# Two heads of a gated recurrence taken through their levels together, in a two-block transformer kernel

**Profiler page.** One profiled execution on the slowest core, in us unless ns is written; L12 is line 12 of the kernel. 1 busy time (PEld: TensorE's weight loads), 2 busy tenths in 40 slices (PEclk: granted clock), 3 DMA queues, 4 the chain that ended last, 5 costly groups with the idle time before them and its releaser, 6 DMA issues.

```text
span 3031.0 us, 39410 instructions
## 1 busy us (share of the span) xinstructions
PE 3004.4 (99%) x14942; PEld 2432.5 (80%) x14942; DVE 1421.2 (47%) x2161; ACT 723.0 (24%) x1430; POOL 2181.2 (72%) x2524
## 2 busy tenths in 40 slices
PE   9999999999999999999999999999999999999998
PEld 7776777888888888887788888888888877888887
DVE  5468556777156422476732212622213767422214
ACT  3433222222021100344411101311103444211003
POOL 6665668988788877754487777877777554877775
PEclk9999999999999999999999999999999999999999
DMA  5322223333333332322133333333333221333332
GB/s 164 78 68 63 76 80 91 98 98 98 98 101 101 100 98 95 94 59 60 56 100 96 97 104 97 91 97 98 98 97 98 64 55 52 102 98 98 104 98 84
DMA packets 468149, 272.90 MB, mean 90 GB/s; under 512 B 21064, under 2 KB 463056, under 8 KB 467960
## 3 DMA queue, kind: packets, MB, share of 16 engines
q1 hardware_dynamic: 466632, 267.75, 29.9%
q10 hardware_dynamic: 1328, 2.64, 0.3%
HBM read 268.21 MB, written 2.12 MB: 89 GB/s over the span
## 4 chain that ended last, share of the span: by engine, by line
PE 87%; DVE 3%; ACT 2%; issue 0%; DVEq 0%; ACTq 0%
PE bank L712 17%; PE bank L713 17%; PE bank L721 17%; PE bank L1240 7%; PE bank L1241 7%; PE bank L1248 7%; PE bank L834 1%; PE bank L842 1%; PE bank L835 1%; PE bank L759 1%; PE bank L760 1%; DVE arena L2380 1%; PE bank L764 1%; PE bank L860 1%; PE bank L1093 1%; PE bank L869 1%
## 5 line engine op out<-in xcount | busy, mean ns | idle before, releaser
L669 POOL TENSOR_TENSOR wl<-raw,wh 128x256 fp32r<-128x256 f32 x2016 | 1621.2, 835 | 278.4 <-PE bank L721 181.2
L662 POOL TENSOR_SCALAR wh<-raw 128x1024 fp32r<-128x1024 f32 x504 | 563.6, 1118 | 550.8 <-PE bank L713 171.6
L712 PE MATMUL bank<-xh,wh 128*128 128x512 f32 x1552 | 610.7, 393 | 0.0
L713 PE MATMUL bank<-xl,wh 128*128 128x512 f32 x1552 | 604.3, 389 | 0.0
L2380 DVE TENSOR_TENSOR arena<-bank,nrm 128x512 f32<-128x512 f32 (+1 forms) x237 | 152.6, 683 | 542.9 <-PE bank L721 541.4
L721 PE MATMUL bank<-xh,wl 128*128 128x512 f32 x1552 | 390.7, 391 | 0.0
L2380 DVE TENSOR_TENSOR arena<-arena 128x512 f32<-128x512 f32 (+1 forms) x372 | 335.7, 908 | 52.7 <-ACT arena L2062 11.7
L712 PEld LDWEIGHTS bank<-xh,wh 128*128 128x128 f32 x1552 | 291.8, 188 | 62.8 <-issue 1.4
L721 PEld LDWEIGHTS bank<-xh,wl 128*128 128x128 f32 x1552 | 289.9, 188 | 64.6 <-issue 4.6
L713 PEld LDWEIGHTS bank<-xl,wh 128*128 128x128 f32 x1552 | 291.4, 188 | 60.3 <-issue 1.2
L712 PE MATMUL bank<-arena_rounded,wh 128*128 128x512 f32 x816 | 319.0, 391 | 1.0 <-DVE arena L2380 1.0
(11 more groups left out here) (371 smaller groups left out, 4123.0 us busy)
## 6 DMA issues: line engine op xcount, KB each, us to landing
raw<-in_ffn_w_gate SPq DMA_DIRECT2D x176, 256.0 KB, 3.1
raw<-in_ffn_w_up SPq DMA_DIRECT2D x176, 256.0 KB, 3.1
raw<-in_ffn_w_down SPq DMA_DIRECT2D x176, 256.0 KB, 2.9
raw<-in_w_in SPq DMA_DIRECT2D x158, 256.0 KB, 3.1
raw<-in_w_up SPq DMA_DIRECT2D x88, 256.0 KB, 3.1
raw<-in_w_gate SPq DMA_DIRECT2D x64, 256.0 KB, 3.0
raw<-in_w_out SPq DMA_DIRECT2D x48, 256.0 KB, 3.0
raw<-in_w_down SPq DMA_DIRECT2D x44, 256.0 KB, 2.9
```

The source lines that it names most:

```text
L662: pool.tensor_scalar(wh[:, s, :], raw[:, s, :], 1.0, 0.0, ALU.mult, ALU.add).then_inc(split, 1)
L669: ins = pool.tensor_tensor(wl[:, s, c], raw[:, s, c], wh[:, s, c].bitcast(F32), ALU.subtract)
L712: pe.matmul(psum, cols(wh, i), xhi, start=(i == 0), stop=False)
L713: ins = pe.matmul(psum, cols(wh, i), xlo, start=False, stop=False)
```

**Starting point.**

| | us |
|---|---|
| median of 3 runs | 3032.52 |
| the profiled execution, its own time | 3032.6 |
| its span in the trace | 3031.0 |
| TensorE matmul busy | 3004.4 (99%) |
| TensorE weight load busy | 2432.5 (80%) |
| VectorE busy | 1421.2 (47%) |
| ScalarE busy | 723.0 (24%) |
| GpSimd busy | 2181.2 (72%) |
| in the 50 us from 1300 on (first layer's recurrence): TensorE busy | 50.00 |
| the same 50 us: VectorE busy | 42.09 |
| the same 50 us: ScalarE busy | 21.88 |
| in the 50 us from 1350 on: TensorE busy | 48.03 |
| the same 50 us: VectorE busy | 33.05 |

**Reference program.**

```python
def hgrn2_mixer(q, f, i, g, lb, norm_g):
    forget = lb + (1.0 - lb) * jax.nn.sigmoid(f.astype(f32))
    log_f = jnp.log(forget)
    k = 1.0 - forget
    ...
    def step(state, inp):
        qt, kt, vt, gt = inp
        b = jnp.cumsum(gt, axis=2)
        diff = jnp.where(causal, b[:, :, :, None, :] - b[:, :, None, :, :], -jnp.inf)
        scores = jnp.einsum('bhtk,bhtsk,bhsk->bhts', qt, jnp.exp(diff), kt)
        o = (jnp.einsum('bhts,bhsv->bhtv', scores, vt)
             + jnp.einsum('bhtk,bhkv->bhtv', qt * jnp.exp(b), state))
        b_last = b[:, :, -1:, :]
        new_state = (jnp.exp(b_last[:, :, 0, :])[..., None] * state
                     + jnp.einsum('bhsk,bhsv->bhkv', kt * jnp.exp(b_last - b), vt))
        return new_state, o
```

**Modification.** The two heads of a pair go through the units together, so a layer has 14 steps in place of 28. `distances`, `exps` and `scaled_pair` work on two heads in one instruction (1024 elements a partition in place of 512) and hold one copy of their results in place of two. Each head of the pair has a PSUM bank of its own, which must be read before the next step. `recurrence_out` runs once for a pair, and its products alternate between the two heads. The grains between steps come from a list, `FILL`. The queries and keys of the third head of another mixer move into the space of `op_hi` and `op_lo`.

```diff
-UNITS = NH * UNIT_LEVELS
+STEPS = NH // 2 * UNIT_LEVELS
+FILL = [4, 3, 4, 3, 4, 3, 4, 3, 4, 2, 2, 2, 1, 0]
...
             def level(n):
-                hh, lv = divmod(n, UNIT_LEVELS)
-                j = hh * DIAGONAL + lv
-                o = SC[n % 2]
+                c, lv = divmod(n, UNIT_LEVELS)
...
-                if n >= 2:
-                    pe.wait_ge(*T.at("lvl_used", n - 2, l))
...
+                for x in range(2):
+                    hh = 2 * c + x
+                    if n:
+                        pe.wait_ge(*T.at("lvl_used", n - 1, x, l))
+                    kk, qq = (hK[:, x, :], hQ[:, x, :]) if lv < DIAGONAL else (hk[:, hh, :], hq[:, hh, :])
+                    for i in range(TT):
+                        a, b = i * P, i * P + P
+                        if lv == 0:
+                            ins = pe.matmul(SC[x][0:64, a + 64:b], kk[:, a:a + 64], qq[:, a + 64:b], start=True, stop=True)
+                        else:
+                            for t in (a, a + 64):
+                                ins = pe.matmul(SC[x][t - a:t - a + 64, t:t + 64], kk[:, t:t + 64], qq[:, t:t + 64],
+                                                start=True, stop=True)
+                    ins.then_inc(*T.up("lvl", n, x, l))
...
-            def recurrence_out(hh):
+            def recurrence_out(c):
...
                 for i in range(TT):
                     t = slice(i * P, i * P + P)
-                    ins = pe.matmul(OB[r:r + HD, t], hi[:, i, hh * HD:hh * HD + HD], scT[:, hh % 2, t], start=True,
-                                    stop=(i == 0))
-                    if i:
-                        ins = pe.matmul(OB[r:r + HD, t], hstate[:, hh % 2, i - 1, :], qd[:, hh % 2, t], start=False,
+                    for x in range(2):
+                        hh = 2 * c + x
+                        ins = pe.matmul(OB[x * HD:x * HD + HD, t], hi[:, i, hh * HD:hh * HD + HD], scT[:, x, t], start=True,
+                                        stop=(i == 0))
+                    for x in range(2) if i else ():
+                        ins = pe.matmul(OB[x * HD:x * HD + HD, t], hstate[:, x, i - 1, :], qd[:, x, t], start=False,
                                         stop=True)
-                ins.then_inc(*T.up("hg_pv", hh, l))
+                ins.then_inc(*T.up("hg_pv", c, l))
...
-                fill(2 if n % 2 == 0 and n < 3 * UNIT_LEVELS else 1)
+                fill(FILL[n], 1 if n < 9 else 2)
...
             def scaled_pair(n):
+                c, lv = divmod(n, UNIT_LEVELS)
+                v.wait_ge(*V.at("lvl_e", c, lv, l))
+                if n:
+                    v.wait_ge(*V.at("lvl", n - 1, 1, l))
...
+                e = hE.rearrange("p x (n two m) -> p two (x n) m", two=2, m=m)
+                tt(early_and_late(zu_at, 2 * S, m), late_and_early(hq_at + 2 * c * S, S * NH * 2, m)[:, ::-1], e, ALU.mult,
+                   "lvl_k", c, lv, l)
```

More of the change, by code:

```diff
@@ L1384, in _, with fill @@
                 grains_tm(("zv", l), xk, 1), grains_fm(("rg", l), xk, 1), grains_fm(("hg", l), xk, 1))
-            stop, due = [None], [0]
-            def fill(n):
+            stop, due = [], [0]
+            def fill(n, ends=1):
                 due[0] += n
-                while due[0] > 0 and stop[0] != now[0]:
+                while due[0] > 0 and stop.count(now[0]) < ends:
                     due[0] -= 1
                     if next(stream, None) == "end":
-                        stop[0] = now[0]
+                        stop.append(now[0])
@@ L1406, in level @@
[L1406 to L1414, removed]
+                    pe.wait_ge(*T.at("lvl_k", c, lv, l))
@@ L1437, in key_values @@
                 ins.then_inc(*T.up("key_values", hh, l))
-            def recurrence_out(hh):
-                r = hh % 2 * HD
-                if hh == 0:
+            def recurrence_out(c):
+                if c == 0:
                     pe.wait_ge(*T.at("ms_read", f"kv{l}"))
-                if hh == 2:
+                else:
                     pe.wait_ge(*T.at("gin", "h", 0, l))
-                pe.wait_ge(*T.at("states", hh, l))
-                for lv in (2, UNIT_LEVELS - 1):
-                    pe.wait_ge(*T.at("lvl_used", hh * UNIT_LEVELS + lv, l))
+                pe.wait_ge(*T.at("states", 2 * c + 1, l))
+                for lv, x in itertools.product((2, UNIT_LEVELS - 1), range(2)):
+                    pe.wait_ge(*T.at("lvl_used", c * UNIT_LEVELS + lv, x, l))
                 for i in range(TT):
                     t = slice(i * P, i * P + P)
-                    ins = pe.matmul(OB[r:r + HD, t], hi[:, i, hh * HD:hh * HD + HD], scT[:, hh % 2, t], start=True,
-                                    stop=(i == 0))
-                    if i:
-                        ins = pe.matmul(OB[r:r + HD, t], hstate[:, hh % 2, i - 1, :], qd[:, hh % 2, t], start=False,
+                    for x in range(2):
[4 more added lines that the diff above has]
+                        ins = pe.matmul(OB[x * HD:x * HD + HD, t], hstate[:, x, i - 1, :], qd[:, x, t], start=False,
                                         stop=True)
-                ins.then_inc(*T.up("hg_pv", hh, l))
+                ins.then_inc(*T.up("hg_pv", c, l))
             def mean_square(tag, c, psum, src):
@@ L1461, in mean_square @@
                 pe.matmul(psum[:, :], C("group"), src, start=True, stop=True).then_inc(*T.up("gms", tag, c, l))
-            for n in range(UNITS):
+            for n in range(STEPS):
                 now[0] = n
-                hh, lv = divmod(n, UNIT_LEVELS)
                 level(n)
[L1467 to L1476, removed]
+                fill(FILL[n], 1 if n < 9 else 2)
+                if n in (0, 4, 8, 10):
+                    keys_turned((0, 4, 8, 10).index(n))
+                if n in (3, 5, 9, 11):
+                    key_values((3, 5, 9, 11).index(n))
+                if n == 2:
                     norm(f"q{l}", [gnt[:, 1, :], qtmp], 1)
-                if n == 6:
+                if n == 4:
                     pe.wait_ge(*T.at("ms_read", f"q{l}"))
                     norm(f"kv{l}", [gnt[:, 0, :]], 2)
-                fill(2 if n % 2 == 0 and n < 3 * UNIT_LEVELS else 1)
+                if n == UNIT_LEVELS:
+                    recurrence_out(0)
+                if n == STEPS - 1:
+                    pe.wait_ge(*T.at("states", NH - 1, l))
+                    mean_square("h", 0, PT, gnt[:, 0, :])
             def recurrence_ends():
-                recurrence_out(3)
+                recurrence_out(1)
                 now[0] = LATENT - 1
@@ L2071, in level_copy @@
             def level_copy(n):
-                hh, lv = divmod(n, UNIT_LEVELS)
-                act.wait_ge(*A.at("lvl", n, l))
+                c, lv = divmod(n, UNIT_LEVELS)
                 m = LEVELS[lv]
[L2075 to L2082, removed]
+                if lv == 0 and c:
+                    act.wait_ge(*A.at("hg_pv", c - 1, l))
+                for x in range(2):
+                    act.wait_ge(*A.at("lvl", n, x, l))
+                    src = SC[x][:, :].rearrange("p (i t) -> p i t", i=TT)
+                    dst = scT[:, x, :].rearrange("p (i t) -> p i t", i=TT)
+                    starts = range(0, P, 2 * m)
+                    for a in starts:
+                        ins = act.activation(dst[a:a + m, :, a + m:a + 2 * m], src[a:a + m, :, a + m:a + 2 * m], ACT.Copy)
+                        ins.then_inc(*A.up(*(("lvl_used", n, x, l) if a == starts[-1] else ())))
             def latent_in(n):
@@ L2122, in exps @@
             def exps(n):
-                hh, lv = divmod(n, UNIT_LEVELS)
-                j = hh * DIAGONAL + lv
+                c, lv = divmod(n, UNIT_LEVELS)
                 if lv == QUAD:
[L2126 to L2130, removed]
+                    act.wait_ge(*A.at("lvl_d", c, lv, l))
+                    act.wait_ge(*A.at("lvl", n - 1, 1, l))
+                    act.activation(hQ[:, :, :], hE[:, :, :], ACT.Exp).then_inc(*A.up())
+                    act.activation(hK[:, :, :], hE[:, :, :], ACT.Exp, scale=-1.0).then_inc(*A.up("lvl_e", c, lv, l))
@@ L2131, in exps @@
                 if lv == 0:
[L2132 to L2135, removed]
+                    act.wait_ge(*A.at("summed", 2 * c + 1, l))
+                    if c:
+                        act.wait_ge(*A.at("lvl_k", c - 1, QUAD - 1, l))
+                        act.wait_ge(*A.at("lvl_e", c - 1, QUAD, l))
                     m = LEVELS[0]
-                    ends = hS[:, hh, :].rearrange("p (n m) -> p n m", n=TT)[:, :, m - 1]
@@ L2138, in exps @@
[L2138 to L2147, removed]
+                    ends = hS[:, 2 * c:2 * c + 2, :].rearrange("p x (n m) -> p x n m", n=TT)[:, :, :, m - 1]
@@ new lines, in exps @@
+                    act.activation(minus_ends.rearrange("p (x n) -> p x n", x=2), ends, ACT.Copy, scale=-1.0)\
+                        .then_inc(*A.up("minus_ends", c, l))
+                    for x, i in itertools.product(range(2), range(TT)):
```

(165 more changed lines are left out.)

57 lines of the change are left out of this document (26 added, 31 removed).

**Estimate beforehand.** TensorE was taken to bound the kernel, busy for all of the 50 us from 1300 on. Savings of 6.5 and 6 us less 4.5 us of waits gave 8 us less, 3024 us, expected between 3014 and 3035 us.

**After the run.** New time over old: 1.013, so slower.

The kernel after takes 3071.89 us (median of 4, 3071.3 to 3073.91) against 3032.2 us before in the same comparison: ratio 1.013, 95% interval 1.0117 to 1.0143. It is 39.7 us slower.

The account below looks back on a forecast made before the run.

Parts of the forecast that it names:

- The first gain: Outputs: alternating halves of the bank, a pair's second head comes nearly free; 1.63 us for each of 4 pairs, 6.5 us.
- The second gain: Switches between levels and wide products: some 0.2 us lost at each, 28 fewer, about 6 us saved.
- the charge for waiting: Single-buffered chain, about 6 us a step, outlasts TensorE's 3 to 5 us in the last five steps; 4.5 us in all.
- The strongest way to be slower: VectorE, 84% busy, bounds single-buffered steps; 28 wait about 0.9 us each, 25 us against 12.5 saved: 3045 us; slower: 0.13.

Follow-up runs that it names:

- the five moves: Against the kernel after: outputs, sum of squares, latent copies and VectorE's latent work put earlier, running sums and ScalarE's root one step later; 3034.16 us, ratio 1.0006.
- four moves: Against the kernel after: outputs, sum of squares, latent copies and VectorE's latent work put earlier, running sums and root left in place; 3041.12 us, ratio 1.003.

**Why the prediction was wrong.**

The prediction was 3024 us, from 12.5 us of gain against 4.5 us of waits; measured were 3071.89 us, slower by 39.7 us against the kernel before.

**The main cause.** TensorE waited 46.1 us in the two layers' recurrences where it had waited 3.9, and worked at the lower clock after the longest waits, for 11.7 us more. The waits come from the order of side work in the engines' queues, now that there is one copy of each buffer. The change put the outputs of the first pair and a sum of squares behind the TensorE grains of their steps, while ScalarE's copies and VectorE's products for the next level stood behind their results. Late in each layer ScalarE's copies that free a bank stood behind exponents which, with one copy of the buffer, wait for the level just before them (8.07 us). With five pieces of work moved to other places, and the buffers, the paired steps and the list of grains left as they were, the kernel took 3034.16 us, against 3032.26 us before. This shows that the order alone makes up most of the loss; whether second copies of the buffers would have hidden the same order was not tried.

**The first gain, outputs of two heads together (predicted 6.5 us): right.** 28 alternating instructions took 1.68 us where 14 had taken 1.63, which makes 6.3 us.

**The second gain, fewer switches between score blocks and wide products (predicted 6 us): right in kind, a little low.** Its own terms, 0.07 us before the block and 0.11 us behind it, make 5.0 us for 28 switches, so 6 was rounded up. Measured were about 0.25 us each, 7 us. When TensorE's added waits and clock loss are taken off, every run is 14 to 17 us shorter than before, so the two gains are there in all of them.

**The step that failed: the charge for waiting, "2 to 2.5 us of waiting a layer, 4.5 us in all".** Measured were about 23 us a layer and nearly 6 us of clock loss. The estimate set the busy time of one step on VectorE (about 6 us) against TensorE's work in a step (6.7 to 8.5 us). That compares throughputs. The busy time was not too low: VectorE's own work for one step took 4.3 us. What it left out is that VectorE also waits in its queue for TensorE: 13.46 us for the outputs, in the step where it was needed most. The time of that step is then TensorE's grains and outputs, and after them VectorE's products, one behind the other.

**Where the waits were sought: half right, and far too small.** The prediction put them in the last five steps, with few grains. In the first layer 10.8 of the 22.9 us of idle time did fall there, 7.6 us of them before the latent values, against the 2 to 2.5 us charged. The other 12.1 us came earlier, most of it as 3.8 us before the fourth step and 7.9 us before the ninth, both behind steps with a nominal 3 or 4 grains, for which nothing was charged. And a nominal 4 was less in fact: the third step's grains stopped after one small product.

**The strongest way to be slower was named with the wrong mechanism.** It had VectorE too busy in steps with single buffers, 3045 us. VectorE was busy for 72 of the 116 us from 1284 on, 62%, and the 25 us of waits that were named came to 46.1. Once its work was in another order VectorE was busy for 86 of the 116 us and TensorE waited 13.1 us in both layers. In one place a busy VectorE was close to having a part: with only the sum of squares moved ahead of its step's grains the kernel took 3070.72 us. ScalarE's copy of the level, behind its root, still ended the wait there, and the scaled pair, behind VectorE's running sums, came only 1 us sooner. Moved a step later together with the root, the sums held up nothing more.

**The clock was not in the sum.** It was granted in full in both stretches of before, and a wait was priced at its own length. Each long wait cost more: behind the 7.6 us before the latent values the granted clock was 0.52 for 6 us, and over both layers the work at low clock took 11.7 us more than at full clock.

What was left after the five moves, 13.1 us idle and 6.7 us of clock loss, was not taken apart further. Whether the paired form would beat the kernel before without it was not tried.

**What to carry to other kernels.**

When two buffers become one, do not only compare how busy each engine is in a step. Write down each engine's queue for one step, and for each item what it waits for: an item that waits for the end of another engine's filler must not stand ahead of what that engine needs next. Put results that others wait for ahead of filler, and price a wait of TensorE with the slow stretch behind it.

**What the runs showed of the hardware that was not expected.**

A wait that is shortened need not bring back its own length, because the slow stretch behind it can stay. When the outputs were made ahead of the grains, the wait before the ninth step fell from 7.89 to 4.42 us in the first layer and from 8.3 to 4.4 in the second, and the clock loss on the work behind it went from 1.56 to 1.58 us and from 2.58 to 2.89 (windows of 1 us).

Nor does a wait of one length have one price. The 3.78 us before the fourth step of the first layer were the same in three kernels, and the work behind them lost 1.7 us in the kernel after, 2.6 us with the outputs moved and 3.1 us with the latent copies moved. A wait of 2.19 us with all five moves was followed by a granted clock of 0.50 from 1371 to 1373 us; one of 2.21 us at the same product with four moves was not, the clock stayed at 1.00. What decides it was not tested. In these runs the loss shrank for good only when whole waits had gone: 5.95 us in the first layer of the kernel after, 3.29 us with all five moves.

VectorE's 128x128 scans (the running sums) had a median of 397 ns before and 876 ns after, with the same shapes. The traces show what ran beside them. Before, with GpSimd (POOL) idle or just done, and after, beside GpSimd's products:

```profile
1297.34 1.04 POOL L662 TENSOR_SCALAR wh<-raw 128x1024 fp32r<-128x1024 f32 x1 [8.51 <-PE bank L861]
1298.59 1.35 DVE L2917 TENSOR_TENSOR_SCAN arena<-arena 128x128 f32<-128x128 f32 x4
```

```profile
1299.06 3.45 POOL L672 TENSOR_TENSOR wl<-raw,wh 128x256 fp32r<-128x256 f32 x4 [0.69 <-PE bank L872]
1299.44 3.35 DVE L2919 TENSOR_TENSOR_SCAN arena<-arena 128x128 f32<-128x128 f32 x4
```

In the first layer of both kernels every scan of 876 ns or more ran beside an instruction of GpSimd, and every scan with GpSimd idle took 390 to 418 ns; only the first scan of each (477 and 461 ns) was short beside GpSimd. No run moved GpSimd's work, so this is what stood side by side and not a cause that was tested.
